# A decoder layer on eight cores: two GLU blocks loaded ahead of K, a shorter ring of high halves, a seventh raw slot, and the whole convolution on VectorE

## The edit

Another order of the loads, other rings and places, and no taps on GpSimd.

LOADS now begins with eight G loads (the value and gate blocks of channel half 0), and the K loads are spread over the G and Q loads that are left. The last 96 columns of the tokens are loaded in parts ahead of G loads, and the other 416 columns in parts ahead of K loads. The ring of high halves has four places for six, and the room is given to a seventh raw slot, which makes the places for loads 17 for 16. The rows of the last layer norm lay behind the transposed x in the old ring; they now lie over the transposed keys, and their load waits for the last scores. VectorE does all four channel tiles of each tap in one operation of 256 elements for 192, and GpSimd only masks the biases. All small tasks are hung behind other units. No load, matmul or gather is added or dropped.

```diff
-CONV_DVE = 3
...
-RAW_SLOTS = 6
-HI_SLOTS = 6
+RAW_SLOTS = 7
+HI_SLOTS = 4
...
-LOADS = ("KGGGGG" * 2 + "KGG" + "GQ" * 4 + "K" + "QQKQQKKK" + "O" * 5 + "XOXXX"
+LOADS = ("G" * 8 + "KGGG" + "KGGQQG" + "KGGQQ" + "K" + "KQQKQQKK" + "O" * 5 + "XOXXX"
          + "V" * 8 + "OO" + "A" * 8 + "W" * 16)
 UNITS = len(LOADS) * LK // UK
...
-PART_AT = {("K", 0): 0, ("K", 1): 1, ("G", 2): 2, ("G", 4): 3, ("G", 6): 4, ("K", 2): 2, ("K", 4): 3, ("K", 6): 4}
+PART_AT = {(kind, n): i for kind in "GK" for i, n in enumerate((0, 1, 2, 4, 6))}
...
-    if i is not None and (kind == "G" or n < 2):
+    if i is not None and kind == "G":
...
-    gb2, e_ = place("gb2", [P, 2, HALF], F32, e_)[0::2]
     assert e_ <= HI_END
+    gb2 = place("gb2", [P, 2, HALF], F32, PX + SLOT_BYTES)[0]
     keysT, LATER = place("keysT", [P, 2 * PH, NK], F32, PX + SLOT_BYTES)[0::2]
...
             for l in range(1, UNITS // 2):
                 load_window(2 * l)
+                load_window(2 * l + 1)
                 load(l)
-            sp.wait_ge(unit_used, UNITS)
+            sp.wait_ge(sc_ps, PH // 2)
             sp.dma_start(gb2[:, :, :], gb_second).then_inc(gb2_in, 16)
             store_half(sp, 0)
...
             pool.wait_ge(par_in, PARAMS)
-            mask_bias(0)
-            mask_bias(1)
-            last_channels(0, 0, TAPS)
-            for n, h in enumerate(range(2, 5)):
-                last_channels(1, 6 * n, 6 * n + 6)
-                mask_bias(h)
-            last_channels(1, 18, TAPS)
-            for h in range(5, HEADS):
+            for h in range(HEADS):
                 mask_bias(h)
             gamma_beta()
...
-            then("G", 10, store_bias)
-            then("G", 11, lambda_exp)
-            when_used("G", 7, keep_glu, 0, 0)
-            when_used("K", 2, gate_sigmoid, 0)
-            when_used("K", 3, first_biases)
-            when_used("G", 15, keep_glu, 0, 1)
+            then("G", 12, keep_glu, 0, 0)
+            then("G", 15, gate_sigmoid, 0)
+            then("G", 15, keep_glu, 0, 1)
+            then("G", 17, store_bias)
+            then("G", 17, lambda_exp)
+            then("G", 21, first_biases)
             then("G", 27, keep_glu, 1, 0)
-            then("K", 6, gate_sigmoid, 1)
+            then("G", 29, gate_sigmoid, 1)
             then("K", 7, keep_glu, 1, 1)
             then("K", 7, keep_queries, 0)
-            then("K", 7, keep_keys, 7, range(0, 4))
-            then("K", 13, exps, 0)
-            then("K", 14, exps, 1)
+            then("K", 9, keep_keys, 7, range(0, 4))
...
-            then("K", 2, glu_transposes, 0, 0)
-            then("G", 19, glu_transposes, 0, 1)
-            then("G", 27, glu_transposes, 1, 0)
+            then("G", 11, glu_transposes, 0, 0)
+            then("K", 0, glu_transposes, 0, 1)
+            then("K", 4, glu_transposes, 1, 0)
             then("K", 6, glu_transposes, 1, 1)
-            then("K", 7, turn_queries, 0)
+            then("K", 6, turn_queries, 0)
             then("K", 8, logits, 0)
             then("K", 9, logits, 1)
-            then("K", 10, turn_queries, 1)
             then("K", 10, turn_maps, 0)
             then("K", 10, logits, 2)
             then("K", 11, turn_maps, 1)
             then("K", 11, logits, 3)
+            then("K", 12, turn_queries, 1)
             then("K", 12, turn_maps, 2)
-            then("K", 12, logits, 4)
             then("K", 13, turn_maps, 3)
-            then("K", 13, logits, 5)
-            then("K", 14, turn_maps, 4)
-            then("K", 14, conv_sums, 0)
-            then("K", 15, turn_maps, 5)
-            then("K", 15, conv_sums, 1)
+            then("K", 13, logits, 4)
+            then("K", 13, conv_sums, 0)
+            then("K", 14, logits, 5)
+            then("K", 14, conv_sums, 1)
+            then("K", 15, turn_maps, 4)
             then("K", 15, logits, 6)
+            then("O", 1, turn_maps, 5)
             then("O", 2, logits, 7)
             then("O", 5, turn_maps, 6)
-            then("O", 7, turn_maps, 7)
+            then("O", 8, turn_maps, 7)
...
-                half = slice(4 * i, 4 * i + CONV_DVE)
+                half = slice(4 * i, 4 * i + 4)
                 dve.wait_ge(conv_in_ok, i + 1)
                 def of_channel(n):
-                    return chan[:, half, n:n + 1].broadcast_to([P, CONV_DVE, OWN])
+                    return chan[:, half, n:n + 1].broadcast_to([P, 4, OWN])
                 def products(tap):
-                    return conv_pr[tap % 3][:, 0:CONV_DVE, :]
+                    return conv_pr[tap % 3][:, :, :]
...
-                dve.wait_ge(pool_conv, 2)
...
-            then("G", 6, bias_by_distance)
-            then("G", 7, lambda_sums)
-            then("G", 13, map_signs)
-            then("G", 23, glu_value, 0)
-            then("G", 25, conv_taps, 0, 0, 4)
-            then("G", 27, conv_taps, 0, 4, 8)
-            then("G", 29, conv_taps, 0, 8, 12)
-            then("G", 31, conv_taps, 0, 12, 16)
-            then("K", 7, conv_taps, 0, 16, 23)
-            then("K", 9, conv_taps, 0, 23, 31)
-            then("K", 9, glu_value, 1)
+            then("K", 1, bias_by_distance)
+            then("K", 1, lambda_sums)
+            then("K", 1, glu_value, 0)
+            then("K", 1, conv_taps, 0, 0, 3)
+            then("G", 17, conv_taps, 0, 3, 6)
+            then("G", 19, map_signs)
+            then("G", 19, conv_taps, 0, 6, 9)
+            then("G", 21, conv_taps, 0, 9, 11)
+            then("K", 3, conv_taps, 0, 11, 15)
+            then("G", 23, conv_taps, 0, 15, 17)
+            then("G", 25, conv_taps, 0, 17, 21)
+            then("G", 27, conv_taps, 0, 21, 23)
+            then("K", 5, conv_taps, 0, 23, 26)
+            then("G", 29, conv_taps, 0, 26, 28)
+            then("K", 7, conv_taps, 0, 28, 31)
+            then("K", 7, glu_value, 1)
+            then("K", 7, conv_taps, 1, 0, 4)
             then("K", 9, query_blocks, 0)
-            then("K", 9, conv_taps, 1, 0, 2)
+            then("K", 9, conv_taps, 1, 4, 10)
             then("K", 11, softmax_start, 0)
-            then("K", 11, conv_taps, 1, 2, 8)
+            then("K", 11, conv_taps, 1, 10, 15)
             then("K", 11, map_weights, 0)
             then("K", 11, softmax_start, 1)
-            then("K", 11, conv_taps, 1, 8, 14)
-            then("K", 13, query_blocks, 1)
+            then("K", 11, conv_taps, 1, 15, 19)
             then("K", 13, map_weights, 1)
             then("K", 13, map_low, 0)
             then("K", 13, softmax_start, 2)
-            then("K", 13, conv_taps, 1, 14, 19)
+            then("K", 13, conv_taps, 1, 19, 24)
             then("K", 13, map_weights, 2)
             then("K", 13, map_low, 1)
             then("K", 13, softmax_start, 3)
-            then("K", 15, conv_taps, 1, 19, 24)
+            then("K", 15, conv_taps, 1, 24, 31)
+            then("K", 15, conv_sum)
+            then("K", 15, query_blocks, 1)
             then("K", 15, map_weights, 3)
             then("K", 15, map_low, 2)
+            then("K", 15, conv_centre)
             then("K", 15, softmax_start, 4)
-            then("K", 15, conv_taps, 1, 24, 30)
-            then("K", 15, map_weights, 4)
+            then("K", 15, conv_square_sum)
             then("K", 15, map_low, 3)
             then("K", 15, softmax_start, 5)
-            then("K", 15, conv_taps, 1, 30, 31)
-            then("K", 15, conv_sum)
+            then("K", 15, conv_scale)
+            then("K", 15, map_weights, 4)
             then("K", 15, map_weights, 5)
             then("K", 15, map_low, 4)
-            then("K", 15, conv_centre)
-            then("K", 15, conv_square_sum)
-            then("K", 15, conv_scale)
+            then("X", 1, softmax_start, 6)
```

More of the change, by code:

```diff
@@ L342, in layer @@
         conv_step = sem("conv_step")
-        pool_tap, pool_conv = sem("pool_tap"), sem("pool_conv")
         cl_tiles, cl_sum, cl_mu, cl_sub, cl_sq = sem("cl_tiles"), sem("cl_sum"), sem("cl_mu"), sem("cl_sub"), sem("cl_sq")
@@ L490, in last_columns @@
                 nc.gpsimd.tensor_tensor(y[:, cols], y[:, cols], gb2[:, 1, cols], ALU.add).then_inc(y_pool, 1)
[L492 to L514, removed]
             def gather(table, slots, arrived, j):
@@ L759, in _ @@
             then("G", 1, load_parameters)
-            then("G", 10, store_bias)
-            then("G", 11, lambda_exp)
-            when_used("G", 7, keep_glu, 0, 0)
-            when_used("K", 2, gate_sigmoid, 0)
-            when_used("K", 3, first_biases)
-            when_used("G", 15, keep_glu, 0, 1)
+            then("G", 12, keep_glu, 0, 0)
[4 more added lines that the diff above has]
+            then("G", 21, first_biases)
             then("G", 27, keep_glu, 1, 0)
-            then("K", 6, gate_sigmoid, 1)
+            then("G", 29, gate_sigmoid, 1)
             then("K", 7, keep_glu, 1, 1)
             then("K", 7, keep_queries, 0)
-            then("K", 7, keep_keys, 7, range(0, 4))
-            then("K", 13, exps, 0)
-            then("K", 14, exps, 1)
```

(38 more changed lines are left out.)

## The program it belongs to

```python
proj = x @ w_in                     # 512 x 2048 @ 2048 x 5120: [q1q2 | k1k2 | v | glu]
attn = diff_attention(q, k, v)      # 8 heads, causal, T5 bias; softmax1 - lam * softmax2
attn = rms_norm(attn) * subln_g * (1 - lambda_init)
a, gate = split(glu_in + b_glu)     # 1024 channels each
h = a * sigmoid(gate)
conv = silu(layer_norm(causal_depthwise_conv31(h) + conv_b))
x = layer_norm(alpha * x + concat(attn, conv) @ w_out)
q = x @ peer_wq                     # product keys: 8 heads x 2 halves x 128
e, g = top16_of_pairs(q, sub_keys)  # 16 experts of 16384 for each head and token
act = gelu(x . u_table[e])
x = layer_norm(alpha * x + sum(g * act * v_table[e]))
```

## Baseline

| | before |
|---|---|
| Time, median of 3 (range) | 743.35 us (741.94 to 743.48) |
| Profiled execution, its time / span of the slowest core | 743.36 us / 741.6 us |
| Spans of the 8 cores | 732.6 to 741.6 us |
| Busy: PE / DVE / ACT / POOL | 73% / 50% / 19% / 28% |
| Moved by DMA | 225.44 MB, mean 304 GB/s |
| Chain that ended last | DMA 48%, PE 36%, DVE 6%, issue 6% |

### Profiler output for the unedited kernel

How to read it: one execution, slowest core, us unless ns; L and a number is a source line. 1 busy time by engine, 2 the same in 40 slices (tenths; PEclk the granted TensorE clock), 3 DMA queues, 4 the chain that set the end, 5 groups by cost and what they waited for, 6 DMA issues and landing times.

```text
span 741.6 us, 6068 instructions; the slowest of 8 cores (732.6 to 741.6 us)
## 1 busy us (share of the span) xinstructions
PE 542.6 (73%) x2174; PEld 269.9 (36%) x2174; DVE 372.9 (50%) x672; ACT 142.7 (19%) x252; POOL 205.1 (28%) x276
## 2 busy tenths in 40 slices
PE   7999979899799999985876545554555555455554
PEld 6677646578268863532221111111111111111112
DVE  3668883997440002454375753844444444444443
ACT  4566343422542111120101010100000000000001
POOL 1001960483000000126225253343333333323301
PEclk9999989999899988886675585557655575666577
DMA  8999897469697399999999999999999999999993
GB/s 246 328 330 309 265 342 239 118 213 287 230 315 271 129 283 342 341 346 340 323 344 342 342 341 325 343 340 341 345 330 333 344 342 333 336 336 343 342 329 131
DMA packets 33518, 225.44 MB, mean 304 GB/s; under 512 B 3912, under 2 KB 4936, under 8 KB 7120
## 3 DMA queue, kind: packets, MB, share of 16 engines
q0 software_dynamic: 18432, 134.23, 53.1%
q1 hardware_dynamic: 12912, 85.20, 34.7%
q10 hardware_dynamic: 2144, 5.62, 3.5%
HBM read 224.49 MB, written 0.54 MB: 303 GB/s over the span
## 4 chain that ended last, share of the span: by engine, by line
DMA 48%; PE 36%; DVE 6%; issue 6%; ACT 2%; POOL 1%; POOLq 0%; DVEq 0%; ACTq 0%
DMA raw<-peer_u,idx 40%; PE psum L881 7%; PE psum L845 7%; PE psum L907 6%; PE psum L858 5%; DMA raw<-weights 4%; DMA raw<-peer_v,idx 3%; PE psum L871 3%; PE psum L1003 2%; PE psum L925 2%; POOL raw L521 1%; DVE junk L1410 1%; PE psum L980 1%; PE psum L990 1%; DVE raw_low L1136 1%
## 5 line engine op out<-in xcount | busy, mean ns | idle before, releaser
L1105 PE MATMUL psum<-raw,spread 128*64 128x512 f32 x512 | 206.1, 952 | 158.3 <-DMA raw<-peer_v,idx 134.8
L1410 DVE SCALAR_TENSOR_TENSOR junk<-raw,x 128x2048 f32<-128x2048 f32 x64 | 146.7, 2292 | 177.5 <-DMA raw<-peer_u,idx 177.5
L1105 PEld LDWEIGHTS psum<-raw,spread 128*64 128x64 f32 x512 | 50.2, 193 | 313.4 <-DVE spread L1419 177.8
L521 POOL DMA_INDIRECT raw<-peer_u,idx x64 | 61.3, 957 | 252.1 <-DVE junk L1410 221.4
L1136 DVE TENSOR_TENSOR raw_low<-raw,hi 128x1024 fp32r<-128x1024 f32 x56 | 69.7, 1283 | 45.1 <-ACT hi L578 45.0
L822 ACT ACTIVATE gelu<-dots 128x1 f32<-128x1 f32 x64 | 12.6, 202 | 345.7 <-DVE junk L1410 345.7
L521 POOL DMA_INDIRECT raw<-peer_v,idx x64 | 70.5, 1101 | 19.5 <-issue 19.2
L578 ACT ACTIVATE hi<-raw 128x1024 fp32r<-128x1024 f32 x56 | 56.8, 1055 | 45.3 <-DMA raw<-weights 36.6
L845 PE MATMUL psum<-actT,hi 128*128 128x512 f32 x128 | 43.3, 421 | 8.7 <-DVE raw_low L1136 5.1
L858 PE MATMUL psum<-actT,hi 128*128 128x512 f32 x128 | 41.9, 409 | 0.3 <-DVE raw_low L1136 0.3
L871 PE MATMUL psum<-hi,actT 128*94 128x512 f32 x128 | 40.0, 393 | 1.0 <-DVE raw_low L1136 1.0
(11 more groups left out here) (180 smaller groups left out, 604.0 us busy)
## 6 DMA issues: line engine op xcount, KB each, us to landing
raw<-weights SPq DMA_DIRECT2D x71, 1024.0 KB, 14.4
raw<-x_loads SPq DMA_DIRECT2D x4, 1024.0 KB, 11.0
x_rest<-x_restT SPq DMA_DIRECT2D x3, 832.0 KB, 16.9
bias_t<-bias_rows ACTq DMA_DIRECT2D x16, 128.0 KB, 7.0
raw<-weights SPq DMA_DIRECT2D x2, 512.0 KB, 8.8
gb<-gb_first ACTq DMA_DIRECT2D x1, 1024.0 KB, 19.3
keysT<-keys_t ACTq DMA_DIRECT2D x1, 1024.0 KB, 10.8
raw<-peer_u,idx POOLq DMA_INDIRECT x64, 22.2
```

Source lines behind the costliest of these rows:

```text
L521: nc.gpsimd.indirect_dma_start(row_buffer(slots[s]), None, table[0], bass.IndirectOffsetOnAxis(idx[:, j:j + 1], 0)).then_inc(arrived[s], 16)
L1105: last = nc.tensor.matmul(psum[h * OWN:(h + 1) * OWN, ACC[b], :], spread[:, j % SPREADS, :], row_buffer(v_slots[j % len(v_slots)])[:, (2 * ...
L1410: nc.vector.scalar_tensor_tensor(junk[:, j % 2, :], row_buffer(u_slots[s]), 1.0, x1[:, :], ALU.mult, ALU.mult, accum_out=dots[:, j:j + 1]) ...
```

## Forecast, written ahead of the run

The prediction took TensorE to set the pace before 260 us and transfers to bound the kernel from there. Its terms, 8 + 4 + 3.3 - 2, made 13 us less: 730 us, range 722 to 742 us.

## Timing with the edit

Change in run time: +0.83%.

The changed kernel is slower by 0.8%: the ratio to the kernel before is 1.0083 with a 95% interval of 1.0059 to 1.0107, from executions at 748.59 and 749.73 us against a median of 743.29 us in four executions of the kernel before. The predicted 730 us and the range of 722 to 742 us missed, on the other side.

The account below looks back on a forecast made before the run.

Parts of the forecast that it names:

- Time lost by TensorE ahead of 260 us reaches the end whole: Before 260 us TensorE sets the pace; whatever it gains there starts the transfer-bound stretch that much earlier, in full.
- The start on G loads is even with the old start: At the kernel's start, G loads bring little work, so it stays bound by transfers; taken as even, no gain or loss.
- Spreading K removes the second wait for weights: 8 us: TensorE's 13.23 us wait at 90.40 us, where G and Q loads stood in a row, mostly goes: 8 us gained.
- The norm of the convolution is done when K ends: 4 us: Around 185 us, the convolution's first half starts earlier, so its norm should be ready when K ends: 4 us gained.
- A seventh slot is worth 3.3 us: One more load of 1 MB lands in the queues' idle stretch before 260 us, at 315 GB/s: 3.3 us gained.
- the ring of four costs 2 us: With four high halves ScalarE runs less far ahead: 2 us set against the gains.
- The wide taps cost zero: VectorE's taps, a third wider, should be no dearer than the 429 ns measured beside GpSimd's taps: zero counted.
- The rival named at the end: Second half's 62 taps on VectorE late for sums behind K's unit 13, delaying low halves: 750 us; slower overall given 0.14.

## Afterwards

### Why the prediction was wrong

K0 to K15 are the 16 units of K in their order. Times are those of core 4, the slowest core of the changed kernel, where nothing else is said; it lost more than most of the others, so means over the eight cores stand beside it. The forecast was 13 us less than before; the executions that can be compared took 748.59 and 749.73 us, some 6 us more.

**The main cause of the loss is where the small tasks stand in the queues of VectorE and ScalarE between units K0 and K4, the taps above all, and not the new order of the loads, the rings or the places by themselves.** The changed kernel took 1.0083 of the time before. With nothing altered but the places of the first channel half's taps (14 for 23 ahead of K4, with the gated values and signs that stand among them) and of the first bias transfers (behind K3 for among the G units), it took 0.9991 (0.9975 to 1.0007). On the mean of the eight cores K4 started at 90.1 us for 97.3 and the attention map at 207.2 us for 214.6 (before: 205.4). The taps have to be among what is moved: with the bias transfers and the copy of the gate block moved and the taps left, the kernel took 1.0096, K4 started at 97.3 us and the map at 214.7.

How much of it belongs to the bias transfers is open. With the taps alone moved the kernel took 1.0078, but on another chip, where all eight cores ran at a mean granted clock of 0.92 to 0.95 from 60 to 200 us, for 0.97 to 0.98 in the changed kernel. K2 and K4 did start earlier there, by 3.5 and 3.1 us on the mean, and it was lost again by the map (214.3 us) while TensorE was busy. What that run shows of the transfers is the wait itself: ScalarE makes the part of the tokens that K2 needs only after issuing bias transfers for up to 3.4 us, and K2 started 2.2 us later than with the transfers moved as well. VectorE stands on the same way: it makes the low halves in order, with 0.67 us of work for a tap (two operations, 0.34 us apart) between them.

The Trainium skill says, in "PSUM — Partial Sum Buffer", section "Engine vs sequencer instructions", that the queues of ScalarE and VectorE are strictly first in, first out. The traces agree: in the run with only the taps moved, the high half of the next unit had started at 61.75 us, and the token part began at 65.23 us, once the issues were over.

Point by point:

- *Time lost by TensorE ahead of 260 us reaches the end whole.* Borne out within one group of runs: with the taps moved beside the bias transfers the map started 7.4 us earlier on the mean than with the copy moved beside them, and the kernel took 7.3 us less (742.9 and 750.24 us). From the kernel before to the changed one the map came 9.2 us later on the mean, 12.5 us on core 4, and the spans grew by 5.5 us, 11.6 us on core 4. The seventh slot gives back some of the difference, by the estimate below 1.6 us.
- *The start on G loads is even with the old start.* Wrong. The first 16 G units, 21.8 us of products at 0.227 us, were done at 42.8 us; before, two K units and ten G units, 24.6 us, were done at 40.5 us, so 5 us are lost there. Then ScalarE waited 2.4 us for TensorE's products before it could copy the gate block, with K0's token part behind it; K0 started at 46.42 us and took 8.29 us for 5.50, at a granted clock of 0.69 from 42 to 50 us. Moving that copy and what follows it ended K1 5.2 us earlier, and only 1.8 us were left of it at K2; on the mean of the cores K1 started 2.8 us earlier and K2 0.9 us later.
- *Spreading K removes the second wait for weights: 8 us.* The 12.62 us wait at 89.92 us is gone, but TensorE's idle time came back ahead of it, as 6.4 us between 54.7 and 74.8 us. This step failed: it weighed TensorE against transfers and left out VectorE. A G unit gives TensorE 1.36 us of work (six products), and its low half costs VectorE 1.2 us; no tap fits between them. Eleven were put among K1's last task and six G units. Even with that cleared the 8 us did not appear: the map then started 1.8 us later than in the kernel before.
- *The norm of the convolution is done when K ends: 4 us.* Wrong. K's last product ended at about 183.0 us before and 193.8 us after, and the first O product followed 6.8 and 8.0 us later. ScalarE's square root still stood behind the last exponential and a high half.
- *A seventh slot is worth 3.3 us, the ring of four costs 2 us.* The ring costs nothing seen: with six high halves and six slots the map started at 216.06 us, with four and six at 215.59 us. The slot was sized too large, as far as the traces tell. In one group of runs, from the start of the map to the end of its span, a core took 532.1 us on the mean with six slots (twelve cores) and 530.5 us with seven (ten cores); the estimate from them is 1.6 us, and single cores of one run differ by up to 5 us.
- *The wide taps cost zero.* Mis-sized. The two means agree (429 ns before, 419 ns after), but the old one was raised by GpSimd's taps running beside it. With the fourth tile put back on GpSimd, VectorE's sums took 348 ns until GpSimd began its taps and 434 ns in the stretch beside them. 31 operations fell into the first stretch, each 0.07 us cheaper than the wide ones of the changed kernel; the estimate is 2.2 us. K4 started 3.7 us earlier in that run on core 4, and 1.2 us earlier on the mean of six cores. The Trainium skill's page "SBUF — State Buffer", section "SBUF: two separate sides", has VectorE operations with two SBUF inputs and GpSimd operations share one port pair under an exclusive lock; that fits the 86 ns more on the mean.
- *The rival named at the end*, the second half's 62 taps too late for the sums behind K13 and 750 us, had the right engine at the wrong place: the time was lost to the first half's taps between K1 and K4, and with six high halves it stays the same. That its 750 us came within 1.5 us of the measured time is luck.

With the copy moved as well the kernel took 0.9949 (0.9929 to 0.9969) of the time before. Its trace is the same up to the map as with taps and bias transfers alone (206.7 and 207.2 us on the mean), so what separates 0.9949 from 0.9991 is not shown. Nor was any run made with the old order of loads and the new rings, so what the order gains by itself is known only as the sum: between nothing and half a per cent for order, slot and wide taps, once the tasks stand well. That is far from the 13 us of the forecast, and where the rest of it stays is not shown beyond the 5 us of the start.

### What to carry to other kernels

When loads are reordered, weigh every engine in each stretch, not only TensorE against the transfers: short units leave the engine that prepares them no room, and small tasks belong beside long units. When a move of tasks brings nothing, read the chain again before it is dropped, since a second in-order queue may stand right behind the first, and read the granted clock of the run too: a move tried on another chip, at another clock, is not yet judged. Read more than one core: the slowest core of one trace made the copy of the gate block and the narrow taps look worth 1.8 and 4.1 us, and the means of the cores said nothing and 1.3 us. A duration taken while a neighbour was contending is no price for the time when it is quiet.

### What was not expected of the hardware

Issuing four bias transfers of 128 KB from ScalarE held up its next operation. In the run with the taps moved alone its queue shows 3.41 us for the four, and the token part starts behind them:

```profile
61.78 3.41 ACTq L604 DMA_DIRECT2D bias_t<-bias_rows  x4
65.23 1.59 ACT L556 ACTIVATE actT<-x_rest 128x1664 fp32r<-128x1664 f32 x1 [2.42 <-issue]
```

And a wait can cost a second time, in the clock. Windows of core 4, the changed kernel and then the one with taps and bias transfers moved (us, PE busy, granted clock, DMA share, GB/s):

```profile
42.00:50.00 8.00, 4.33 (x12) 0.69 1.01 350
50.00:60.00 10.00, 10.00 (x44) 0.90 0.93 310
60.00:70.00 10.00, 6.91 (x30) 1.00 0.75 230
70.00:80.00 10.00, 7.60 (x27) 0.83 1.01 279
```

```profile
42.00:50.00 8.00, 5.21 (x16) 0.79 0.99 335
50.00:60.00 10.00, 10.00 (x48) 1.00 0.95 325
60.00:70.00 10.00, 9.28 (x41) 1.00 0.98 325
70.00:80.00 10.00, 10.00 (x46) 1.00 0.96 245
```

The clock has the levels 1.2 and 2.4 GHz, and a stretch at 0.69 or 0.83 has a part at the lower one. In the changed kernel it fell behind both waits; in the other one, which idled for only 0.7 us from 60 to 70 us, it stayed at 1.00 from 50 us to 160 us. A wait is not the only thing that goes with a lower clock: in the run with the taps moved alone it was 0.81 from 88 to 99 us, with TensorE busy throughout, and the cause of that is not shown.
